# One decoder layer on one core: the order of the work ahead of and beside the first tile's experts

## The chip, the cores and the metric

The kernel runs on one core of one Trainium2 chip. The metric is the time of one execution on the device in microseconds (us), the median of several runs. The core's engines have queues of their own that run in order: TensorE (PE, with PEld for its weight loads), VectorE (DVE), ScalarE (ACT), GpSimd (POOL) and SyncE (SP, which only issues DMAs here). They meet in semaphores.

## The reference, cut to what matters

Sequence 512 (four tiles of 128 tokens), width 1024, everything in float32:

```python
hn = rms_norm(h, g_mix); proj = hn @ w_in                  # q, six k/v parts, gates, u, v, merge gates
o_nsa = nsa_attention(...)      # 8 heads: compressed blocks, selected blocks, window; all causal
o_gmlp = chunked_gmlp(u, v)     # inside 128-token chunks
h = h + (mg0 * (o_nsa @ w_nsa_out) + mg1 * (o_gmlp @ w_gmlp_out)) @ w_mix_out
h = h + memory_cross_attention(rms_norm(h, g_xattn), rms_norm(mem, g_mem), w_xq, w_xkv, w_xo)
hn = rms_norm(h, g_peer)        # PEER: 8 heads; the 16 best of 128 x 128 product keys
h = h + sum_e gate_e * gelu(hn . peer_u[e]) * peer_v[e]    # 128 experts per token
out = rms_norm(h, g_final)
```

Attention is causal, so the first 128 tokens need nothing of the later ones. The experts' rows (4 KB of peer_u and 4 KB of peer_v for each token and expert) are gathered from device memory: 128 tokens by one expert slot is one gather of 512 KB.

## The kernel before, in words

The four tiles are cut into two chunks (`CHUNKS`): chunk 0 is tile 0, chunk 1 is tiles 1 to 3. There are three stretches.

**Stretch A** (the loop over `FIRST`, and what each engine does ahead of it). All four tiles are normalised and turned, and all projections of `w_in` run for all four tiles at once, 512 columns wide (`cols`, `product`, L705; `rows`, L716 for what comes out by tokens). Then come the compression MLP (L764), gMLP, compressed attention and the keys and values of the memory tokens (`xk`, `xv`). The selected and the window branch give 64 units (tile, branch, head); `attend` works on three at a time: scores of unit i, transposes of the probabilities of i-2 (`PT_LAG`), output of i-4 (`O_LAG`, L855). Beside the units of tiles 1 to 3 lies the rest of chunk 0: merge products and gates (`y`), output projection (`mix`), norm (`nx`), cross-attention (`xq`, `xa`, `xo`) and norm (`np`), so that tile 0 is ready for its experts when the attention of tile 3 ends.

**Stretch B** (the loops over `G` in `range(ALL0)`, 64 groups): the experts of tile 0, two rows of U and two of V in a group. POOL issues one gather for each row (L615). VectorE does a dot product of 1024 with each row of U (`dots`, L1555), weighs (`weigh0`), and adds each row of V into `h` (`add_row0`, L1575). A head has 8 groups; in the fifth of them VectorE picks the 16 best of the next head (`topk0`), for which TensorE projects in the first (`project0`, L949). After the dots and adds of group G each engine goes through the list `BESIDE[G]`, which `interleaved` fills from the rest of chunk 1 (`y` to `np`) and then the expert projections `q1` and scores `s1` of the first three heads (`EARLY_HEADS`) and the first choice `t1` of tiles 1 to 3. It spreads them by a table of costs over groups 2 to 61; what is behind `t1` falls into groups 62 and 63.

**Stretch C**: the experts of tiles 1 to 3, 96 groups of four rows of U and four of V, where TensorE weighs and sums the rows of V (`mix1`, L1018) and the projections of heads 3 to 7 run in between (`project1`, L967). VectorE's first dot here waits for a copy of the input (`copy_hp1`) that ScalarE makes after all that stands in its lists of stretch B.

Weights come in 70 panels of 1 MB through four slots (`W`, `NSLOT`), one queue on SP in one order; a panel is loaded once the last result from the slot's panel before is done (`last_result`). Results of TensorE go through PSUM banks in turn, eight in A and six in B; a bank is used again after its last reader. Each engine runs the same items in the same order.

## Time and profile before

| | us |
|---|---|
| median of 3 runs | 2073.26 (2073.09 to 2081.83) |
| the profiled execution | 2075.64, span of its trace 2073.6 |
| TensorE busy | 1659.0 (80%) |
| VectorE busy | 1237.5 (60%) |
| ScalarE busy | 514.7 (25%) |
| POOL busy | 1036.4 (50%) |
| moved by DMA | 639.53 MB, 308 GB/s over the span |

The span is cut into 40 slices of 51.8 us; a digit is the busy share of a slice in tenths. "Busy" of TensorE is the time in which a matmul was in the pipe; float32 takes two passes, two entries in the trace, for each matmul. The mean of one entry is longer than its share of the busy time, since they overlap: the pitch is busy time over count.

### The profile page before, as it was taken

The numbers are of one execution on the slowest core, as the hardware profiler recorded it, in microseconds if no ns is written. First come the engines' busy times: TensorE is split into PE (matmuls) and PEld (weight loads), VectorE is DVE, ScalarE is ACT, GpSimd is POOL, SyncE is SP. The second block draws the span as 40 slices with busy tenths as digits, with TensorE's granted clock in tenths as the row PEclk, the third lists the DMA queues.
The fourth block names the chain that finished last, engine by engine and source line by source line (L and its number), as shares of the span: only waits on it lengthen the run. The fifth ranks groups of instructions, "written<-read, shape, count | busy, mean of one in ns | idle before, by whom it ended". The sixth has DMA issues, their size and how long they took to land.

```text
span 2073.6 us, 18168 instructions
## 1 busy us (share of the span) xinstructions
PE 1659.0 (80%) x5664; PEld 972.0 (47%) x5664; DVE 1237.5 (60%) x3151; ACT 514.7 (25%) x1203; POOL 1036.4 (50%) x1071
## 2 busy tenths in 40 slices
PE   7999999898889829573459998778777778778786
PEld 3586888677555715362234444333232333333232
DVE  1121342344759776879838666766676677667744
ACT  2030235343122121412113222322222122222211
POOL 0000000000646556546657777777777777777772
PEclk9989999899999959786679999999999898999998
DMA  6222133322888898868889999999999999999995
GB/s 260 73 91 102 61 119 139 160 82 104 339 325 309 335 354 325 306 216 315 299 308 378 420 420 420 419 419 420 420 419 420 419 419 420 420 419 420 419 420 205
DMA packets 163103, 639.53 MB, mean 308 GB/s; under 512 B 18368, under 2 KB 18624, under 8 KB 152000
## 3 DMA queue, kind: packets, MB, share of 16 engines
q0 software_dynamic: 147456, 536.94, 65.4%
q1 hardware_dynamic: 14400, 92.00, 11.6%
q10 hardware_dynamic: 1152, 9.44, 1.2%
q8 instruction: 46, 0.75, 0.1%
q14 instruction: 49, 0.40, 0.0%
HBM read 636.21 MB, written 2.10 MB: 308 GB/s over the span
## 4 chain that ended last, share of the span: by engine, by line
DMA 21%; POOL 10%; PE 9%; DVE 5%; issue 4%; ACT 1%; ACTq 0%; SPq 0%; DVEq 0%; POOLq 0%
DMA U<-peer_u_dram,row_no 13%; DMA V<-peer_v_dram,row_no 7%; PE bank L1018 6%; POOL U L615 5%; POOL V L615 5%; DVE U L1555 3%; PE bank L967 3%; DMA pw<-peer_w_dram 1%; PE bank L979 0%; DVE h L1644 0%; DVE hot L1533 0%; DVE hot L1531 0%; DVE sel L1535 0%; ACT L1041 0%; DVE h L1575 0%
## 5 line engine op out<-in xcount | busy, mean ns | idle before, releaser
L1018 PE MATMUL bank<-V,diag 128*128 128x512 f32 x1520 | 733.8, 640 | 180.7 <-DMA V<-peer_v_dram,row_no 179.8
L615 POOL DMA_INDIRECT V<-peer_v_dram,row_no x512 | 519.2, 1014 | 311.4 <-DVE h L1575 159.8
L615 POOL DMA_INDIRECT U<-peer_u_dram,row_no x512 | 504.0, 984 | 178.6 <-issue 129.6
L1555 DVE CUSTOM_DVE_ANT_0 U<-U,bank 128x1024 f32<-128x1024 f32 x384 | 445.8, 1217 | 244.1 <-DMA U<-peer_u_dram,row_no 216.1
L1018 PEld LDWEIGHTS bank<-V,diag 128*128 128x128 f32 x1520 | 302.7, 204 | 601.5 <-issue 355.8
L620 POOL COPY row_no<-eidx 128x16 uint32<-128x16 uint32 x32 | 9.2, 289 | 494.7 <-DVE eidx L1538 494.5
L705 PE MATMUL bank<-hnT,W 128*128 128x384 f32 (+2 forms) x736 | 215.3, 453 | 8.0 <-DVE yT L1439 6.3
L1555 DVE CUSTOM_DVE_ANT_0 U<-U,hp 128x1024 f32<-128x1024 f32 x128 | 156.3, 1221 | 30.1 <-DMA U<-peer_u_dram,row_no 29.9
L1575 DVE SCALAR_TENSOR_TENSOR h<-V,wgt,h 128x1024 f32<-128x1024 f32 x128 | 164.6, 1286 | 9.9 <-DMA V<-peer_v_dram,row_no 9.4
L705 PEld LDWEIGHTS bank<-hnT,W 128*128 128x128 f32 x736 | 123.3, 196 | 97.3 <-issue 64.1
L1204 ACT ACTIVATE diag<-ident,wgt 128x128 f32<-128x128 f32 x380 | 121.3, 390 | 116.3 <-PE bank L1018 106.7
L1244 ACT ACTIVATE gel<-dot 128x4 f32<-128x4 f32 x96 | 19.7, 205 | 472.6 <-DVE dot L1555 472.3
L967 PE MATMUL bank<-hnX,pw 128*128 128x384 f32 x256 | 96.9, 537 | 45.5 <-DMA pw<-peer_w_dram 24.8
L967 PEld LDWEIGHTS bank<-hnX,pw 128*128 128x128 f32 x256 | 53.4, 212 | 88.1 <-DMA pw<-peer_w_dram 26.5
L1214 ACT ACTIVATE gel<-dot 128x2 f32<-128x2 f32 x64 | 13.0, 203 | 262.6 <-DVE dot L1555 262.5
L1560 DVE TENSOR_TENSOR wgt<-gel,gate 128x4 f32<-128x4 f32 (+1 forms) x160 | 26.3, 164 | 83.8 <-ACT gel L1244 70.1
L716 PE MATMUL bank<-W,yT 128*128 128x256 f32 x256 | 61.9, 407 | 11.8 <-DMA W<-w_panels_dram 11.8
L705 PE MATMUL bank<-hnX,W 128*128 128x128 f32 (+1 forms) x256 | 59.9, 394 | 12.6 <-issue 12.6
L1110 ACT ACTIVATE pr<-sm,nmax 128x128 f32<-128x128 f32 (+3 forms) x64 | 35.9, 561 | 107.0 <-DVE nmax L1413 102.8
L716 PEld LDWEIGHTS bank<-W,yT 128*128 128x128 f32 x256 | 52.4, 206 | 20.2 <-issue 12.1
L716 PE MATMUL bank<-W,xoT 128*128 128x256 f32 x256 | 58.2, 389 | 0.7 <-DVE xoT L1475 0.7
L855 PEld LDWEIGHTS bank<-vsw,pt 128*128 128x128 f32 x320 | 42.2, 197 | 31.7 <-issue 30.2
(206 smaller groups left out, 1813.7 us busy)
## 6 DMA issues: line engine op xcount, KB each, us to landing
W<-w_panels_dram SPq DMA_DIRECT2D x70, 1024.0 KB, 6.8
pw<-peer_w_dram SPq DMA_DIRECT2D x8, 1152.0 KB, 8.1
pw<-peer_w_dram ACTq DMA_DIRECT2D x8, 1152.0 KB, 7.5
U<-peer_u_dram,row_no POOLq DMA_INDIRECT x512, 12.2
V<-peer_v_dram,row_no POOLq DMA_INDIRECT x512, 12.2
gain<-gains_dram SPq DMA_DIRECT2D x5, 512.0 KB, 9.9
h<-x_dram SPq DMA_DIRECT2D x4, 512.0 KB, 6.6
out_dram<-hp SPq DMA_DIRECT2D x4, 512.0 KB, 6.5
```

Source lines behind the costliest of these rows:

```text
L615: pool.indirect_dma_start(dst, None, table, bass.IndirectOffsetOnAxis(ap=row_no[:, slot, e:e + 1], axis=0)).then_inc(signal, 16)
L705: mm = pe.matmul(dst, w(k), act(k), start=(k == 0), stop=(k == k_tiles - 1))
L716: mm = pe.matmul(dst[:, n * 256:(n + 1) * 256], act(k), w[:, k, :], start=(k == 0), stop=(k == KD - 1))
L855: mm = pe.matmul(dst[:, 0:DK], pt[:, u % 3, kb * P:(kb + 1) * P], vsw[:, kb, br - 1, g * DK:(g + 1) * DK], start=(kb == 0), stop=(kb == t))
L967: mm = pe.matmul(bank[:, PROJ1, 0:N1 * P], pw[:, k, p * P:(p + 1) * P], hnX[1][:, k, :], start=(k == 0), stop=(k == KD - 1))
L1018: mm = pe.matmul(bank[:, OUT1[i] + n, :], diag1[:, g % 2, j, :], V1[g % VG][:, j, n * 512:(n + 1) * 512], start=(k == 0 and j == 0), stop= ...
L1110: act.activation(pr[:, i % 4, 0:n], sm[:, i % 3, 0:n], ACT.Exp, bias=nmax[:, i:i + 1], scale=DK_SCALE, accum_out=rsum[:, i:i + 1]).then_in ...
L1204: ins = act.activation(diag[:, slot, j, :], ident[:], ACT.Copy, scale=wgt[:, e0 + j:e0 + j + 1])
L1244: act.activation(gel[:, k * GE:(k + 1) * GE], dot[:, k * GE:(k + 1) * GE], ACT.Gelu)\
L1555: ins = dve.tensor_tensor_reduce(out=u_rows[j], in0=u_rows[j], in1=act_rows, scale=1.0, scalar=0.0, op0=ALU.mult, op1=ALU.add, accum_out=d ...
L1560: dve.tensor_tensor(wgt[:, es], gel[:, es], gate[:, slot, es], ALU.mult).then_inc(signal, 1)
L1575: dve.scalar_tensor_tensor(out=h[:, 0, :], in0=V0[:, G % VG0, j, :], scalar=wgt[:, e:e + 1], in1=h[:, 0, :], op0=ALU.mult, op1=ALU.add).th ...
```

## The change: the first tile alone, the other three tiles' whole work beside its experts

Stretch A is cut down to tile 0 and what needs no tile (keys and values of the memory, norms and turning of tiles 1 to 3). Chunk 0's projections, compression (7 of 31 blocks), attention and the layers behind it run 128 columns wide; its merge gates (`mg`) are computed ahead, beside the attention. All this for tiles 1 to 3 (`second_part`) goes in front of the old items of `interleaved`, with new costs, over groups 0 to 61, and each group's list is cut into four parts that stand between its dots and adds. Panels: the projections' fourteen are loaded a second time (84 in all); stretch A has five slots, the projections of chunk 1 three (0 to 2), then slot 5 is added, and `xo` again has three. Sizes and places of buffers change with it; stretch C and the tile's expert work keep their instructions, except that the last two of the eight rows of U loaded ahead for C wait for the last groups of B. The engines' `item` functions get the new keys (`q`, `kvc`, `ks`, `kw`, `vsw`, `gates`, `v`, `vn`, `hid`, `u`, `cmp`, `spatial`, `c`, `att`), with the instructions that stood in straight code.

```diff
+CMP_COLS = [(0, P // STRIDE - 1), (P // STRIDE - 1, NCMP)]
...
-BESIDE_FROM, BESIDE_GROUPS = 2, 62
+BESIDE_GROUPS = 62
...
-NSLOT = 4
...
+def projections(ch):
+    out = [("q", ch, c) for c in range(4)] + [("kvc", ch, c) for c in range(4)] + [("ks", ch), ("kw", ch)]
+    out += [("vsw", ch, t) for t in tiles_of(ch)] + [("gates", ch)] + [("v", ch, t) for t in tiles_of(ch)]
+    return out + [("hid", ch, 0), ("hid", ch, 1), ("vn", ch)] + [("u", ch, c) for c in range(4)]
+def norms(s):
+    return [("norm", s, i) for i in range(len(NORM_SETS[s]) + 2)]
+def compression(ch):
     n = CHUNKS[ch][1]
+    return [("spatial", ch, t) for t in tiles_of(ch)] + [("c", ch, i) for i in range(n + 2)]
+def attention(ch):
+    return [("att", ch, i) for i in range(PER_TILE * CHUNKS[ch][1] + O_LAG)]
+def memory_part(ch):
+    n = CHUNKS[ch][1]
+    x, p = norms(f"x{ch}"), norms(f"p{ch}")
+    out = [("mix", ch, 0, i) for i in range(n)]
+    out += [it for i in range(n) for it in (("mix", ch, 1, i), x[i])] + x[n:]
+    out += [("xq", ch, c) for c in range(KD)] + [("xa", ch, e) for e in range(XH * n + 3)]
+    out += [("xo", ch, 0, i) for i in range(n)]
+    return out + [it for i in range(n) for it in (("xo", ch, 1, i), p[i])] + p[n:]
...
-    cost = {"y": 12, "mix": 7, "nx": 2, "xq": 5, "xa": 3, "xo": 8, "np": 4, "q1": 4, "s1": 4, "t1": 20}
...
+def first_part():
+    cost = {"spatial": 2, "c": 4, "xk": 4, "xv": 7, "att": 3, "mg": 4, "norm": 3}
+    mem = norms("mem")
+    out = norms("mix0") + projections(0)
+    at = out.index(("gates", 0))
+    out = out[:at] + mem[:2] + out[at:] + mem[2:] + [("cmp", 0)]
+    out += spread(compression(0), [("xk", 0, c) for c in range(KD)], cost)
+    fill = [("xv", 0, j, t) for j in range(2) for t in range(NM)]
+    fill = spread(fill, norms("mix1"), cost)
+    out += spread(attention(0), spread([("mg", 0, c) for c in range(KD)], fill, cost), cost)
+    return out + [("ot", 0, 0)] + [("y", 0, c) for c in range(KD)] + memory_part(0)
+def second_part():
+    out = projections(1) + [("cmp", 1)] + compression(1) + attention(1)
+    return out + [("ot", 1, t) for t in tiles_of(1)] + [("y", 1, c) for c in range(KD)] + memory_part(1)
+FIRST, SECOND = first_part(), second_part()
+def interleaved():
+    cost = {"q": 6, "kvc": 6, "ks": 6, "kw": 6, "vsw": 4, "gates": 6, "v": 8, "vn": 5, "hid": 8, "u": 6, "cmp": 2,
+            "spatial": 3, "c": 6, "att": 3, "ot": 2, "y": 17, "mix": 8, "norm": 4, "xq": 6, "xa": 3, "xo": 8,
+            "q1": 6, "s1": 2, "t1": 18}
+    seq = list(SECOND)
+    for hd in range(EARLY_HEADS):
+        seq += [("q1", hd, 0), ("q1", hd, 1), ("s1", hd, 0), ("s1", hd, 1)] + ([("t1", 0)] if hd == 0 else [])
+    total = sum(cost[i[0]] for i in seq[:seq.index(("t1", 0)) + 1])
+    done, out = 0, [[[] for _ in range(4)] for _ in range(ALL0)]
+    for it in seq:
+        at = min(4 * ALL0 - 1, done * 4 * BESIDE_GROUPS // total)
+        out[at // 4][at % 4].append(it)
+        done += cost[it[0]]
+    q1 = next(g for g in range(ALL0) if any(("q1", 0, 0) in part for part in out[g]))
+    assert q1 > (PH - 2) * NG0 + max(TOPK_AT, SCORES_AT, PROJECT_AT)
+    return out
...
+def panel_turns():
+    turns = [(p, i % 5) for i, p in enumerate(first)]
+    n_own = sum(p[0] in ("q", "kvc", "kT", "vsw", "v", "w1k", "w1v", "u") for p in second)
+    turns += [(p, i % 3) for i, p in enumerate(second[:n_own])]
+    merges = [p for p in second if p[0] == "merge"]
+    for p in second[n_own:]:
+        if p[0] in ("nsa_out", "gmlp_out"):
+            turns.append((p, 0 if p[0] == "nsa_out" else 1))
+        elif p[0] == "merge":
+            turns.append((p, (2, 5)[merges.index(p) % 2]))
+    rest = [p for p in second[n_own:] if p[0] not in ("nsa_out", "gmlp_out", "merge")]
+    turns += [(p, (0, 1, 2, 5)[i % 4] if p[0] != "xo" else i % 3) for i, p in enumerate(rest)]
+    seen, last, out = [0] * 6, [None] * 6, []
+    for p, s in turns:
+        out.append((p, s, seen[s], last[s]))
+        seen[s] += 1
+        last[s] = used[p]
...
+        W = [at(f"W{s}", [P, 2048], kb) for s, kb in enumerate((40.25, 48.25, 56.25, 112, 120, 136))]
...
+            for i, (name, s, turn, before) in enumerate(turns):
+                if name == ("nsa_out", 0, 0):
+                    need(sp, ("turn", norm_no("mem", NM - 1), 1))
+                    sp.dma_start(pw[:], peer_w[0]).then_inc(pw_loaded, 16)
+                if s == 5 and turn == 0:
+                    sp.wait_ge(ot_ready, NT)
+                    sp.wait_ge(og_ready, NT)
                 if before:
+                    need(sp, before)
+                sp.dma_start(W[s][:, :], w_panels[SOURCE[name[0], name[2]]]).then_inc(panel_loaded[s], 16)
+                if i == 4:
+                    gain(1)
+                if i == 9:
+                    for t in range(1, NT):
+                        tile(t)
+                    gain(2)
+                    gain(3)
...
+                    if g == 1 and j == 2:
+                        pool.wait_ge(dots0_done, (ALL0 - 2) * GE0)
                     u_row(g, j)
...
             for G in range(ALL0):
+                beside(BESIDE[G][0])
+                beside(BESIDE[G][1])
+                act.wait_ge(dots0_done, (G + 1) * GE0)
+                act.activation(gel[:, e:e + GE0], dot[:, e:e + GE0], ACT.Gelu).then_inc(gelu0_done, 1)
+                beside(BESIDE[G][2])
+                if hd + 1 < PH and k == PROJECT_AT:
+                    copy_query0(hd + 1)
+                if hd + 1 < PH and k == TOPK_AT:
+                    next_head0(hd + 1)
+                    soft(hd + 1)
+                beside(BESIDE[G][3])
 
...
                         dots([U0[G % UG0][:, j, :]], hp0[:], k * GE0 + j, dots0_done)
+                        if j == 0:
+                            beside(BESIDE[G][0])
                     if G:
                         add_row0(G - 1, j)
+                    if G < ALL0:
+                        if j == 0:
+                            beside(BESIDE[G][1])
                 if G == ALL0:
                     break
+                beside(BESIDE[G][2])
                 if hd + 1 < PH and k == TOPK_AT:
                     topk0(hd + 1)
...
+                beside(BESIDE[G][3])
```

## Rows read from the trace of the kernel before

**Rows 1.** Windows: length, busy us of each engine, granted clock, DMA share, GB/s

```profile
0.00:490.00 490.00, 466.09 (x2373) 351.67 (x2374) 137.26 (x531) 144.58 (x329) 3.99 (x15) 0.94 0.33 123
490.00:1054.00 564.00, 385.94 (x1509) 270.19 (x1508) 438.15 (x914) 133.15 (x255) 306.92 (x271) 0.82 0.80 298
1054.00:2074.00 1020.00, 806.99 (x1784) 350.19 (x1784) 662.09 (x1707) 237.00 (x620) 725.47 (x786) 0.93 0.99 403
```

**Rows 2.** Windows again, shorter stretches, same columns

```profile
0.00:16.00 16.00, 5.09 (x29) 4.65 (x30) 6.32 (x10) 9.69 (x17) 3.35 (x14) 1.00 0.83 339
...
520.00:675.00 155.00, 137.59 (x463) 83.27 (x461) 115.30 (x223) 35.78 (x59) 87.60 (x80) 0.94 0.87 328
735.00:775.00 40.00, 3.35 (x15) 2.55 (x13) 30.95 (x70) 7.36 (x14) 19.54 (x17) 0.50 0.96 368
824.00:896.00 72.00, 38.95 (x141) 25.88 (x139) 63.52 (x151) 30.30 (x62) 38.51 (x36) 0.74 0.79 285
991.00:1083.00 92.00, 47.39 (x132) 26.71 (x132) 55.26 (x104) 11.33 (x29) 53.39 (x47) 0.74 0.82 300
```

**Rows 3.** Groups by line and shape, TensorE, 0 to 490: busy us, mean ns

```profile
L705 PE MATMUL bank<-hnT,W 128*128 128x128 f32 x256 | 32.0, 286 | 0.4 <-DMA W<-w_panels_dram 0.4
L764 PE MATMUL bank<-blk,W 128*128 128x62 f32 x128 | 21.1, 348 | 1.7 <-DMA W<-w_panels_dram 1.7
L855 PE MATMUL bank<-vsw,pt 128*128 128x64 f32 x275 | 44.2, 290 | 2.3 <-issue 2.3
```

**Rows 4.** The same groups, TensorE, 490 to 1054

```profile
L705 PE MATMUL bank<-hnT,W 128*128 128x384 f32 x256 | 85.5, 493 | 6.3 <-DVE yT L1439 6.3
L716 PE MATMUL bank<-W,yT 128*128 128x256 f32 x192 | 44.8, 398 | 8.5 <-DMA W<-w_panels_dram 8.5
```

**Rows 5.** The same groups, VectorE, 521 to 1054

```profile
L1575 DVE SCALAR_TENSOR_TENSOR h<-V,wgt,h 128x1024 f32<-128x1024 f32 x128 | 164.6, 1286 | 9.9 <-DMA V<-peer_v_dram,row_no 9.4
L1555 DVE CUSTOM_DVE_ANT_0 U<-U,hp 128x1024 f32<-128x1024 f32 x128 | 156.3, 1221 | 30.1 <-DMA U<-peer_u_dram,row_no 29.9
```

**Rows 6.** Timeline 484 to 524: start us, us, engine, line, op [idle before it]

```profile
486.82 1.04 ACT L1040 ACTIVATE hp<-h 128x1024 f32<-128x1024 f32 x1
489.87 1.28 DVE L1292 SCALAR_TENSOR_TENSOR hp<-h,rinv,gain 128x1024 f32<-128x1024 f32 x1
491.07 0.68 DVE L1409 CUSTOM_DVE_ANT_0 sm<-bank,causal 128x512 f32<-128x512 f32 x1
492.45 0.68 DVE L1409 CUSTOM_DVE_ANT_0 sm<-bank,causal 128x512 f32<-128x512 f32 x1
504.09 3.81 PE L949 MATMUL bank<-hnX,pw 128*128 128x128 f32 x32 [0.95 <-issue]
509.12 0.50 DVE L1495 MAX8 hv<-bank 128x8 f32<-128x128 f32 x2 [6.92 <-PE bank L957]
517.57 0.23 DVE L1543 TENSOR_SCALAR gate<-ex,pst 128x16 f32<-128x16 f32 x1
518.00 1.12 POOL L615 DMA_INDIRECT U<-peer_u_dram,row_no  x1 [0.29 <-POOL row_no L620]
```

**Rows 7.** Weight panels' DMAs, before 490 and after 521: KB, us to landing

```profile
W<-w_panels_dram SPq DMA_DIRECT2D x50, 1024.0 KB, 4.9
...
W<-w_panels_dram SPq DMA_DIRECT2D x20, 1024.0 KB, 8.8
```

**Rows 8.** Timeline of TensorE, 975 to 1100

```profile
990.83 8.16 PE L967 MATMUL bank<-hnX,pw 128*128 128x384 f32 x16 [1.22 <-DVE hnX L1304]
999.57 5.43 PE L967 MATMUL bank<-hnX,pw 128*128 128x384 f32 x16 [0.58 <-ACT pq L1191]
1063.31 7.78 PE L967 MATMUL bank<-hnX,pw 128*128 128x384 f32 x16 [9.74 <-DMA pw<-peer_w_dram]
```

**Rows 9.** Timeline of VectorE and of POOL where the last stretch begins

```profile
1081.82 1.22 DVE L1555 CUSTOM_DVE_ANT_0 U<-U,bank 128x1024 f32<-128x1024 f32 x1 [28.00 <-ACT bank L1239]
...
1083.32 0.94 POOL L615 DMA_INDIRECT U<-peer_u_dram,row_no  x1 [15.04 <-DVE dot L1555]
```

More of the change, by code:

```diff
@@ new lines, in panels_of @@
+def panels_of(it):
+    k, ch, i = it[0], it[1], it[2] if len(it) > 2 else 0
+    if k in ("q", "kvc", "u", "xq"):
+        return [(k, ch, i // 2)]
+    if k in ("ks", "kw"):
+        return [("kT", ch, 0)]
+    if k == "vsw":
+        return [(k, ch, 0)]
+    if k == "v":
+        return [(k, ch, 0), (k, ch, 1)]
+    if k == "hid":
+        return [(("w1k", "w1v")[i], ch, j) for j in range(2)]
+    if k == "xk":
+        return [("xkv", ch, i // 2)]
+    if k == "xv":
+        return [("xkv", ch, 4 + 2 * i + j) for j in range(2)]
+    if k == "mg":
+        return [("merge", ch, i)]
+    if k == "y":
+        out = [("nsa_out", ch, i // 4), ("gmlp_out", ch, i // 4)]
+        return out if ch == 0 else out + [("merge", ch, i)]
+    if k in ("mix", "xo"):
+        return [(k, ch, 2 * i + j) for j in range(2)]
+    return []
@@ L218, in spread @@
+SOURCE = {}
+for key, n in (("q", 2), ("kvc", 2), ("kT", 1), ("vsw", 1), ("v", 2), ("w1k", 2), ("w1v", 2), ("u", 2), ("xkv", 8),
+               ("nsa_out", 2), ("gmlp_out", 2), ("merge", 8), ("mix", 4), ("xq", 4), ("xo", 4)):
+    for j in range(n):
+        SOURCE[key, j] = len(SOURCE)
 def spread(a, b, cost):
     def price(it):
-        return cost[it[1] if it[0] == "item" else it[0]]
+        return cost[it[0]]
     out, total_a, total_b = [], sum(map(price, a)), sum(map(price, b))
@@ L249, in first_part @@
-    return out + [("ot", t) for t in range(1, NT)]
-FIRST = first_part()
+    cost = {"spatial": 2, "c": 4, "xk": 4, "xv": 7, "att": 3, "mg": 4, "norm": 3}
[6 more added lines that the diff above has]
+    fill = spread(fill, norms("mix1"), cost)
@@ new lines, in panel_turns @@
+def panel_turns():
+    used = {}
+    for part in (FIRST, SECOND):
+        for it in part:
+            for p in panels_of(it):
+                used[p] = results(it)[-1]
+    names = list(used)
+    first, second = [p for p in names if p[1] == 0], [p for p in names if p[1] == 1]
+    turns = [(p, i % 5) for i, p in enumerate(first)]
[14 more added lines that the diff above has]
+        last[s] = used[p]
+    return out
@@ L255, in at_least, with psum_turns @@
+def psum_turns():
+    out, last, used = {}, [None] * 8, [0] * 8
+    for part, banks in ((FIRST, 8), (SECOND, 6)):
+        for i, n in enumerate(n for it in part for n in results(it)):
+            b = i % banks
+            out[n] = (b, used[b], last[b])
+            used[b] += 1
+            last[b] = n
+        if banks == 8:
+            last_before = list(last)
+    return out, last_before, last
 def at_least(eng, sem, value):
@@ L751, in _, with hidden @@
-            filled(mm, ("gates",))
-            for t in range(NT):
-                rows(("v", t), lambda k: hnT[:, k, t * P:(t + 1) * P], ("v", 0), 0)
-            for i, name in enumerate(("w1k", "w1v")):
-                pe.wait_ge(blk_ready, 8 * (i + 1))
+                product(name or it, lambda k: w[:, k, c % 2 * P:(c % 2 + 1) * P], act, KD, width)
+            def hidden(ch, i):
+                lo, hi = CMP_COLS[ch]
+                pe.wait_ge(blk_ready, 16 * ch + 8 * (i + 1))
                 w = []
-                for j in range(2):
-                    has_panel(pe, (name, j))
-                    w.append(panel((name, j), BLOCK // 4, HID))
-                dst = begin(("hid", i))
+                for name in panels_of(("hid", ch, i)):
+                    has_panel(pe, name)
+                    w.append(panel(name, BLOCK // 4, HID))
+                dst = begin(("hid", ch, i))
@@ L1576, in add_row0, with beside @@
                                          in1=h[:, 0, :], op0=ALU.mult, op1=ALU.add).then_inc(row0_added, 1)
+            def beside(part):
+                for it in part:
+                    if it[0] == "t1":
+                        topk1(it[1])
+                    elif it[0] not in ("q1", "s1"):
+                        item(it)
             topk0(0)
```

1063 lines of the change are left out of this document (494 added, 569 removed).

## The prediction

> **What bounds the kernel now.** I read the windows of the three stretches first. In A, to 490 us, TensorE is busy 466 of 490 us and nothing else is near that: A is bound by TensorE [rows 1]. In B TensorE is busy 386 of 564 us and VectorE 438: VectorE leads, with some 110 us of waits in its own order, and TensorE idles 178 us. C moves 403 GB/s with the DMA engines at 0.99: it is bound by the gathers and by nothing that this change touches [rows 1]. So the change carries TensorE work from a full stretch into one that has 178 us of TensorE room and 126 of VectorE's. It removes no product; it only fills idle time. The shorter windows show what this room is made of. From 520 to 675 the items `y` run and TensorE is busy 138 of 155: no room. From 735 to 775, between the norm `x` and `xq`, it is busy 3 of 40, at a granted clock of 0.50; in cross-attention (824 to 896) 39 of 72; from 991 to 1083, with the first expert projections, 47 of 92 [rows 2]. The room is latency of chains, paced by VectorE's experts, more than free time.
>
> **Costs of one piece.** A pass of TensorE is busy time over count: 128 columns 32.0/256 = 0.125 us, 62 columns with two panels (`hid`) 21.1/128 = 0.165, short ones (L855) 44.2/275 = 0.161 [rows 3]; 384 columns 85.5/256 = 0.334, 256 columns 44.8/192 = 0.233 [rows 4]. A group of tile 0's experts costs VectorE 2 dots of 1.22 and 2 adds of 1.29 [rows 5], with the weighing about 5.2 us; a choice of 16 takes from 509.12 to 517.8, 8.7 us [rows 6], once in 8 groups, so 1.1: 6.3 us a group.
>
> **Stretch A after the change.** Passes of 128 columns: 14 projection outputs x 16, 8 gate pairs x 32, 16 outputs of `y` x 8, 8 of `xq` x 16 = 736, 92 us. Of 256 columns: `vsw` 16, `v` 32, `xk` 128, `xv` 128, `mix` 64, `xo` 64 = 432, 101 us. `hid` 128 passes, which a narrower block doesn't shorten, 21 us. Everything short (16 attention units, turns, scores, compressed attention, cross-attention) some 284 passes, 46 us. Sum 260 us, against 466. What isn't covered: the start, 11 of the first 16 us [rows 2]; behind `mix` and behind `xo` nothing else is left to fill the norm, and from ScalarE's square at 486.82 to the end of the norm at 491.15 is 4.3 us, with an add of 0.7 ahead and a copy behind 5 to 6 each time, 11; TensorE's restart after idling, where 16 passes took 8.16 instead of 5.43 us, 2.7 twice [rows 6, 8]; two panels late at 4.9 us each [rows 7], 10; hand-overs in `ot`, `y`, `xa` and ScalarE's load in attention, 15 as an estimate. Together 52, so the norm of tile 0 ends at 312 us (bounds: 285 with little more than start and norms, 340 with all of this half as long again), where it now ends at 491.15. The panels don't bound it: 46 of them at 4.9 us, even one after the other, are 225 us. From the norm to the first gather now 27 us pass, of which 13 are the rest of tile 3's attention ahead of the projection at 504.09; from there to the gather at 518.00 it is 13.9 us [rows 6]. That rest goes; turning and copying stay, 2.7 as an estimate. First gather at 312 + 2.7 + 13.9 = 329, 189 us earlier.
>
> **Stretch B after the change.** The cost table says which item meets which groups. Its sum up to `t1` is 749 over 62 groups, 12.1 each: projections 147 (12.2 groups), compression 41 (3.4), attention 156 (12.9), `y` 136 (11.3), `mix` to the last norm 229 (19), first expert head 34. In each part both engines must finish, and since TensorE can be only six banks ahead, and VectorE not at all, the part lasts as long as the slower one.
> - Projections: 224 passes of 384 columns 75, 144 of 256 columns 34, gates 48 short passes 8, `hid` 21, one `project0` 4.5 [rows 3, 4, 6]: 142. VectorE has 12.2 x 6.3 = 77 and some 16 of its own: TensorE decides. Two panels come late by the slots: with three, `w1k`'s second panel must wait for the last `v`, and `w1v`'s second for the first `hid`. A panel lands in 8.8 us beside the gathers [rows 7]: 17.6. With 2 us from the gather to TensorE's start, 161.
> - Compression: VectorE 3.4 x 6.3 = 21 and about 15 of its own, with ScalarE's exponentials waited for inside an item: 36 at least, 45 taken, 55 at most.
> - Attention: two units follow each other on VectorE after 1.38 us at the widest tile [rows 6]; I take 1.3 for all 48, 62 us, and 12.9 x 6.3 = 81: 143. TensorE needs about 2.2 a unit, 108 with `project0`: VectorE decides. With the turning of the outputs 145.
> - `y`: the window 520 to 675 has 138 us of TensorE for the same eight items, about one `project0` in it [rows 2]; now 139, a second pair of output panels that waits for the first, 8.8, and start and end 3: 151. VectorE has 11.3 x 6.3 + 13 = 84.
> - `mix` to `np`: `mix` and `xo` 192 passes each, 90; `xq` 128 at 0.334, 43; the 15 items of `xa` now lie in 3.7 groups instead of 8.2, and 72 us [rows 2] become 3.7 x 6.3 plus some 19, 43; turning 8; two or three `project0` 12: 196. Late panels at the start of `mix` and, since `xo` has three slots, at its second half, 17.6; the gap between `mix` and `xq`, 40 us now with seven groups' steps in between, shrinks to about 8; hand-overs 3: 224. VectorE has 19 x 6.3 + about 40 = 160.
>
> Sum 161 + 45 + 145 + 151 + 224 = 726 us from the first gather to the first expert projection of tiles 1 to 3, which so starts at 1055; now it starts at 990.83 [rows 8], 473 after the gather. Even with no gap anywhere it is 142 + 36 + 143 + 139 + 196 = 656. With 189 us gained ahead and 4 behind, the point of no gain is 473 + 193 = 666.
>
> One rule of the Trainium skill bears on the late panels. The landing rows are 4.9 us without gathers and 8.8 us with them [rows 7]. The page "DMA: Bandwidth & Descriptors", section "Anatomy of one DMA — SWDGE (gpsimd) path", fits a DMA (on the software path) as about 2.0 us plus bytes over 436 GB/s, which would be an estimate of 4.4 us for a panel; the row without gathers is close to it, the other twice that. By the page's figure the five late panels of B would cost 22 instead of 44 us. I go by the row.
>
> **The end of B and C.** From the first expert projection to C's first dot it now takes 91 us, to 1081.82, at which VectorE had waited 28.00 us for ScalarE's copy [rows 8, 9]. The chain is two projections and a score per head, about 18 us, with 9.74 us for the next weights between heads [rows 8]; three heads make 73. The denser lists bring it near that, 72: 19 us less. But the copies of head 1 and 2 now stand ahead of the last two Gelus on ScalarE, so tile 0's last adds, for which POOL holds back the V rows of C, end 7 us before that dot, where POOL now has all buffers full and idles 15.04 us [rows 9]. That is about 12 gathers of 0.52 MB fewer on hand, at C's 403 GB/s [rows 1] 15 us. Left over: 4 us less.
>
> **Sum.** -189 (A) + 253 (B, 726 for 473) - 4 = +60. The span goes from 2073.6 to 2134, a profiled execution to 2136. The median of the runs is 2.4 below the profiled one: 2133 us, 2.9% slower.
>
> **Rivals.**
> 1. *The idle time is really filled* (the other side). The panels land before they are asked for, norms and hand-overs find the other engine ready, and A ends at its low bound, the first gather at 302, 216 us earlier; B takes 656, 183 more; with the 4 us of the end that is -37, about 2036. For it: TensorE was 95% busy in A with such items mixed. Against it: the parts of B have slots and chains that wait by construction. It decides where B's length is under 666 us with A as I sum it, or under 690 with the gather at 302.
> 2. *It comes out even*: over 50 of the 70 us of gaps in B are covered, B takes 660 to 675 with A as summed: 2068 to 2083, taken as 2075.
> 3. *The chains lock* (slower still). With VectorE's item of attention tied to ScalarE's exponential, two table loads a group and TensorE's transposes, each of the 52 steps waits 1.2 us more: +62, about 2195. For it: VectorE waited 28 us for ScalarE at the end, and B idles 178 us on TensorE now [rows 1, 9]. Against: three units of slack, about 8 us, between a score and its use.
>
> That stretch A doesn't shrink has no chance of its own, since its products and not its panels set it.
>
> **How the numbers follow.** Chances: the sum above 0.58, rival 1 0.18, rival 2 0.10, rival 3 0.14. Less than 0.5% can't be told from no change for this kernel. Faster 0.18, within 0.5% 0.09, slower 0.73. The likeliest case by itself spans 2090 to 2180 (A 285 to 340 is -27 to +28, compression 36 to 55 is -9 to +10, and the gaps of B, 70 us, from 50 to 90); the range reaches towards rivals 1 and 3: 2050 to 2195.
>
> **What would show it.** First gather between 302 and 357 us; windows of B after it with TensorE near 90% in the projections and in `y` and near 70% in attention, with VectorE full there; gaps of TensorE on weight panels ahead of the two `hid`, the fifth `y`, the first `mix` and the second half of `xo`; the first L967-like projection 650 to 780 us after the gather; C unchanged in rate and length. If VectorE never waits for TensorE in the projections, or the gather comes after 370, the sum is wrong.

## The result, and the profile after

The changed kernel takes 2096.62 us (median of 4 runs, 2095.48 to 2100.37), the kernel before 2073.18 on the same chip (4 runs, 2067.05 to 2081.83): ratio 1.0113, interval 1.0074 to 1.0152. It is slower by 1.1%, or 23 us. The forecast was 2133, 60 us slower, with a range of 2050 to 2195: the direction came true, the size is about a third. The profiled execution took 2095.75, its span 2094.0, 20.4 us more than before.

The page after; the first rows are busy us and share of the span by engine, then the granted clock of TensorE in 40 slices:

```profile
PE 1738.1 (83%) x6032; PEld 1057.7 (51%) x6032; DVE 1237.7 (59%) x3167; ACT 539.4 (26%) x1232; POOL 1024.8 (49%) x1072
PEclk9799989775569999798889999899989999898999
DMA packets 165123, 654.27 MB, mean 312 GB/s; under 512 B 18592, under 2 KB 18848, under 8 KB 152224
```

The digits 5, 5, 6 of the clock (slices 10 to 12, 471 to 628 us) lie in the compressed attention and, from 495 on, the attention of tiles 1 to 3. The windows of the new stretches answer to [rows 1]; columns as there:

```profile
0.00:295.00 295.00, 260.05 (x1634) 238.38 (x1635) 69.74 (x250) 82.89 (x177) 4.42 (x17) 0.92 0.53 205
295.00:1033.00 738.00, 636.37 (x2528) 449.58 (x2527) 470.30 (x1138) 211.90 (x416) 274.86 (x250) 0.83 0.66 234
...
1102.00:2094.00 992.00, 797.03 (x1740) 344.31 (x1740) 662.82 (x1707) 234.06 (x614) 716.45 (x778) 0.92 1.00 409
```

TensorE is now busy 636 of 738 us in B, where it was busy 386 of 564: the work was carried over, and B grew with it. Four timeline rows mark the seams; they answer to [rows 6, 8, 9]:

```profile
295.14 1.12 POOL L661 DMA_INDIRECT U<-peer_u_dram,row_no  x1 [0.29 <-POOL row_no L666]
...
1033.24 7.44 PE L1012 MATMUL bank<-hnX,pw 128*128 128x384 f32 x16 [1.26 <-DVE hnX L1361]
...
1095.34 0.94 POOL L661 DMA_INDIRECT V<-peer_v_dram,row_no  x1 [15.56 <-DVE h L1626]
...
1101.79 1.22 DVE L1606 CUSTOM_DVE_ANT_0 U<-U,bank 128x1024 f32<-128x1024 f32 x1 [7.22 <-ACT bank L1294]
```

| stretch | before | forecast | after | after minus before |
|---|---|---|---|---|
| start to first gather | 518.0 | 329 | 295.1 | -222.9 |
| first gather to first expert projection of tiles 1 to 3 | 472.8 | 726 | 738.1 | +265.3 |
| from there to C's first dot | 91.0 | 72 | 68.6 | -22.4 |
| C's first dot to the end | 991.8 | 1007 | 992.2 | +0.4 |

The sum is +20.4, the difference of the spans. The parts of B, from a second row of windows:

```profile
295.00:390.00 95.00, 95.00 (x394) 69.70 (x394) 54.49 (x121) 13.74 (x29) 41.26 (x40) 0.97 0.76 280
390.00:429.00 39.00, 29.27 (x142) 28.97 (x141) 9.63 (x16) 0.93 (x5) 9.07 (x9) 0.57 0.66 251
...
495.00:650.00 155.00, 150.61 (x610) 99.06 (x609) 125.96 (x412) 88.02 (x186) 56.67 (x53) 0.67 0.54 176
...
661.00:805.00 144.00, 135.46 (x452) 82.36 (x452) 75.25 (x143) 32.65 (x48) 47.09 (x43) 0.97 0.65 237
```

And what TensorE waited for inside and between them (the wait stands in brackets):

```profile
395.95 13.86 PE L786 MATMUL bank<-blk,W 128*128 128x48 f32 x64 [4.57 <-DMA W<-w_panels_dram]
414.97 13.86 PE L786 MATMUL bank<-blk,W 128*128 128x48 f32 x64 [5.16 <-DMA W<-w_panels_dram]
...
661.12 4.21 PE L754 MATMUL bank<-qT,W 128*128 128x384 f32 x6 [9.29 <-ACT qT L1186]
...
734.05 4.28 PE L754 MATMUL bank<-qT,W 128*128 128x384 f32 x8 [5.10 <-DMA W<-w_panels_dram]
...
805.37 29.50 PE L764 MATMUL bank<-W,yT 128*128 128x256 f32 x128 [3.69 <-DMA W<-w_panels_dram]
...
863.42 1.97 PE L747 MATMUL bank<-ident,xn 128*128 128x128 f32 x8 [13.42 <-DVE xn L1347]
...
1001.87 19.22 PE L764 MATMUL bank<-W,xoT 128*128 128x256 f32 x80 [3.99 <-DMA W<-w_panels_dram]
```

Projections 157 us (161 forecast), compression 43 (45), attention from 495 to 661 166 (145), `y` 144 (151), `mix` to the last norm 228 (224).

The 9.29 us ahead of `y` stand against ScalarE, but ScalarE itself waited for VectorE:

```profile
660.19 0.31 ACT L1225 ACTIVATE ex<-best,pst 128x16 f32<-128x16 f32 x1 [4.71 <-DVE pst L1574]
...
660.50 0.58 ACT L1186 ACTIVATE qT<-bank 128x512 f32<-128x512 f32 x1
```

The copy of `qT` stands behind the exponential of tile 0's next choice of 16, which VectorE works on from 654.57 to 663.2. The forecast had spread such a choice as 1.1 us over each group; here it falls as one block where TensorE has nothing else to do.

The other 12 of the 21 us over the forecast lie inside the attention. Windows of 20 us:

```profile
510.00:530.00 20.00, 19.17 (x64) 12.50 (x65) 18.36 (x68) 14.12 (x37) 9.77 (x9) 0.54 0.71 238
530.00:550.00 20.00, 20.00 (x56) 11.27 (x55) 15.70 (x49) 10.36 (x23) 6.54 (x6) 0.50 0.55 178
550.00:570.00 20.00, 18.43 (x56) 11.39 (x55) 18.98 (x73) 9.31 (x20) 5.06 (x5) 0.50 0.51 171
570.00:590.00 20.00, 20.00 (x63) 12.76 (x63) 13.27 (x47) 10.26 (x23) 5.27 (x7) 0.50 0.55 182
590.00:610.00 20.00, 20.00 (x75) 14.04 (x75) 9.32 (x27) 7.30 (x15) 3.74 (x4) 0.57 0.33 106
610.00:630.00 20.00, 20.00 (x112) 12.59 (x111) 18.62 (x60) 15.25 (x29) 8.50 (x8) 1.00 0.47 145
```

From about 512 to 605 TensorE is granted half its clock (the 1.2 GHz level) while it is busy 18 to 20 of every 20 us. VectorE, which should have been the slower one, is busy only 9 to 16 us in three of these windows; in the other two it is nearly full (the one from 550 holds a choice of 16), and again behind 610, where the clock is back. One unit in the slow stretch, scores, output, transposes, as the timeline of TensorE has it:

```profile
552.28 1.65 PE L860 MATMUL bank<-ksT,qT 64*128 64x384 f32 x2
553.85 1.54 PE L870 MATMUL bank<-vsw,pt 128*128 128x64 f32 x6
555.19 0.85 PE L878 MATMUL bank<-ident,pr 128*128 128x128 f32 x3
```

It repeats after 3.69 us (555.97). In the kernel before, the same item of the widest tile, at full clock beside cross-attention instead of experts:

```profile
486.07 1.12 PE L845 MATMUL bank<-kwT,qT 64*128 64x512 f32 x2
487.12 1.10 PE L855 MATMUL bank<-vsw,pt 128*128 128x64 f32 x8
488.07 0.61 PE L863 MATMUL bank<-ident,pr 128*128 128x128 f32 x4
```

It repeats after 2.53 us, although it has a third more columns. The same widest item at half clock, in the first experiment below, takes 4.75 us (from 609.66 to 614.42). The forecast took 2.2 us a unit for TensorE and 3.0 for VectorE with its experts (143 us over 48 units); at 3.69 TensorE is the slower one.

### The profile page after: what moved, and what is told of

It is laid out like the page before. It is cut to its first block, busy times and chain, and to the rows that moved or that the text cites. A ratio compares the mean times of both kernels' runs of the same rounds, so it can differ in the third digit from the quotient of the medians.

```text
span 2094.0 us, 18978 instructions
## 1 busy us (share of the span) xinstructions
PE 1738.1 (83%) x6032; PEld 1057.7 (51%) x6032; DVE 1237.7 (59%) x3167; ACT 539.4 (26%) x1232; POOL 1024.8 (49%) x1072
## 4 chain that ended last, share of the span: by engine, by line
PE 50%; DMA 24%; DVE 10%; POOL 8%; issue 5%; ACT 2%; SPq 0%; ACTq 0%; DVEq 0%; POOLq 0%
PE bank L754 19%; DMA V<-peer_v_dram,row_no 12%; DMA U<-peer_u_dram,row_no 8%; PE bank L764 8%; PE bank L1062 7%; POOL U L661 4%; POOL V L661 4%; DVE U L1606 4%; PE bank L1012 3%; PE bank L860 3%; PE bank L786 3%; PE bank L870 2%; DMA W<-w_panels_dram 2%; DMA pw<-peer_w_dram 2%; PE bank L994 1%
## 5 line engine op out<-in xcount | busy, mean ns | idle before, releaser
L661 POOL DMA_INDIRECT V<-peer_v_dram,row_no x512 | 512.2, 1000 | 581.6 <-DVE h L1626 442.9
L754 PE MATMUL bank<-hnT,W 128*128 128x128 f32 (+1 forms) x960 | 218.7, 390 | 0.8 <-issue 0.8
L754 PEld LDWEIGHTS bank<-hnT,W 128*128 128x128 f32 x960 | 150.6, 198 | 65.0 <-issue 3.3
L870 PEld LDWEIGHTS bank<-vsw,pt 128*128 128x128 f32 x320 | 54.4, 247 | 41.7 <-issue 40.3
L870 PE MATMUL bank<-vsw,pt 128*128 128x64 f32 x320 | 63.6, 344 | 2.2 <-ACT pt L1144 1.2
L764 PE MATMUL bank<-W,yT 128*128 128x256 f32 x256 | 57.6, 387 | 4.5 <-DMA W<-w_panels_dram 3.7
L786 PE MATMUL bank<-blk,W 128*128 128x14 f32 (+1 forms) x256 | 52.8, 382 | 9.7 <-DMA W<-w_panels_dram 9.7
L786 PEld LDWEIGHTS bank<-blk,W 128*128 128x128 f32 x256 | 52.6, 320 | 10.1 <-issue 10.0
```

The lines of the kernel that those rows point to most:

```text
L661: pool.indirect_dma_start(dst, None, table, bass.IndirectOffsetOnAxis(ap=row_no[:, slot, e:e + 1], axis=0)).then_inc(signal, 16)
L754: mm = pe.matmul(dst, w(k), act(k), start=(k == 0), stop=(k == k_tiles - 1))
L764: mm = pe.matmul(dst[:, n * 256:(n + 1) * 256], act(k), w[:, k, :], start=(k == 0), stop=(k == KD - 1))
L786: mm = pe.matmul(cols_c, w[k // 8][:, k % 8, c * P:(c + 1) * P], blk[:, i, k, :, lo:hi], start=(k == 0), stop=(k == BLOCK // 2 - 1))
L870: mm = pe.matmul(dst[:, 0:DK], pt[ch][:, (u - u0) % 3, kb * P:(kb + 1) * P], vsw[:, kb, br - 1, g * DK:(g + 1) * DK], start=(kb == 0), sto ...
```

## The experiments

My theory after the comparison: the attention of tiles 1 to 3 is long because TensorE is at its lower clock there; the end came out better than forecast because the 15 us for fewer rows gathered ahead (the prefetch term) were nothing, and shorter than before because the lists got denser. Rivals: the parts of attention are long because VectorE has too many groups of experts beside them, or because items wait in the four-part order. Ratios are to the kernel before on the same chip, with their intervals.

**Fewer groups of experts beside attention.** Changed kernel with

```diff
-            "spatial": 3, "c": 6, "att": 3, "ot": 2, ...
+            "spatial": 3, "c": 6, "att": 2, "ot": 2, ...
```

> The changed kernel with one number of the planner's table altered: an attention item of the later tiles counts 2 instead of 3, so that the 52 items meet about 9.5 groups of the first tile's experts instead of 12.9, and all other items more. Theory (each part of the stretch lasts as long as the slower engine, and in attention that is VectorE): attention falls from 156 us by 3.4 groups of 6.3 us, to about 135, the other parts have TensorE as the slower engine and don't grow; the whole about 20 us less, 2076. Rival (attention is set by TensorE at the half clock granted there, 0.50 from 530 to 590 us): attention stays at 150 or more, the whole is within 5 us of 2096. Second rival: the other parts grow by what attention loses, no change either, with attention shorter in the trace.

Measured 2083.22 us, ratio 1.0052 (1.0026 to 1.0078), 13 us less than the changed kernel. But the attention is no shorter. It runs from 493.90 until its first outputs are turned at 660.85, where it was 495.21 to 648.93: 13 us longer. Windows of this kernel:

```profile
530.00:550.00 20.00, 20.00 (x58) 11.75 (x58) 13.93 (x49) 9.77 (x23) 6.15 (x6) 0.50 0.35 108
...
610.00:630.00 20.00, 20.00 (x58) 11.84 (x57) 9.46 (x30) 8.79 (x16) 3.74 (x4) 0.50 0.26 83
...
495.00:650.00 155.00, 149.24 (x481) 92.60 (x479) 100.94 (x353) 73.20 (x159) 38.72 (x36) 0.55 0.37 121
```

TensorE is busy 18 to 20 of 20 us at 0.50 from 510 until 630, VectorE 101 of 155 us in all. That is against the rival of VectorE: it had room, and giving it more shortened nothing. So it went as the first rival says for the attention, but not for the whole. What was gained lies behind: no 9.3 us wait for ScalarE's copy (0.69 now), and with fewer groups spent before them the later parts come sooner to the first expert projection, 1021.80 for 1033.24.

**The prefetch term.** Kernel before, with the V rows of stretch C held back until the copies for head 2 are nearly done:

```diff
+            pool.wait_ge(sc_copied, 2 * EARLY_HEADS - 2)
+            pool.wait_ge(proj1_done, 2 * EARLY_HEADS - 1)
             for g in range(NGRP):
```

> The kernel before, with one wait more: POOL issues the first V rows of the last stretch only when the first projection of the third early head is done, about 10 us ahead of the stretch's first dot instead of 25. That is the missing head start of the changed kernel alone. By my prediction's term, 12 gathers fewer on hand cost 15 us: 2088. Rival: nothing is lost, since in the kernel before POOL then idles 15 us on full buffers and TensorE sets the pace of the first groups: within 4 us of 2073.

Measured 2073.2 us, ratio 1.0018 (0.9987 to 1.0048): no change. POOL's first V row of C and VectorE's first dot:

```profile
1068.30 0.93 POOL L615 DMA_INDIRECT V<-peer_v_dram,row_no  x1 [15.73 <-PE bank L969]
...
1078.24 1.22 DVE L1557 CUSTOM_DVE_ANT_0 U<-U,bank 128x1024 f32<-128x1024 f32 x1 [27.71 <-ACT bank L1241]
```

The rows start 10 us ahead of the dot instead of 24 (1057.41 before, after which all buffers were full), and the end doesn't move. In the changed kernel they start 6 us ahead, and C is no longer there either. The first 37 us of C, in the kernel before and in the changed one:

```profile
1083.00:1120.00 37.00, 33.94 (x92) 17.35 (x92) 35.08 (x109) 13.00 (x32) 24.96 (x27) 0.92 0.93 347
...
1102.00:1139.00 37.00, 29.83 (x80) 15.44 (x81) 31.79 (x102) 11.91 (x27) 26.24 (x29) 0.86 1.02 409
```

The last number is the rate in GB/s. With the buffers full the gathers ran at 347 here; without them they run at 409, in the kernel of this experiment too, and catch up. My 15 us for "12 gathers fewer on hand" were a price for something that costs nothing here.

**Only the end, in the kernel before.** Nothing of tile 0's split; the projections of heads 1 and 2, which stood in groups 62 and 63, spread:

```diff
+    for g in (62, 63):
+        out[g] = []
+    for g, part in ((59, [("q1", 1, 0)]), (60, [("q1", 1, 1), ("s1", 1, 0)]), (61, [("s1", 1, 1)]),
+                    (62, [("q1", 2, 0)]), (63, [("q1", 2, 1), ("s1", 2, 0), ("s1", 2, 1)])):
+        out[g] = out[g] + part
```

> The kernel before, with the early expert heads 1 and 2 spread over groups 59 to 63 instead of all in groups 62 and 63; nothing else. Theory (the changed kernel's end of the stretch is 22 us shorter only by where these items stand): the last stretch's first dot comes near 1060 us instead of 1082, the whole 18 to 22 us less, about 2053. Rival (the last stretch's length depends on what was gathered ahead): the first dot is earlier, but the stretch longer by 10 to 15 us, the whole 2063 to 2068.

Measured 2055.87 us, ratio 0.9921 (0.9891 to 0.9951), 16 us by the ratio: faster than both kernels. The 18.32 us for which TensorE waited for ScalarE's `pq` ahead of head 1's second projection in the kernel before (at 1042.24) are gone:

```profile
985.30 7.88 PE L972 MATMUL bank<-hnX,pw 128*128 128x384 f32 x16 [1.22 <-DVE hnX L1309]
...
1036.53 7.88 PE L972 MATMUL bank<-hnX,pw 128*128 128x384 f32 x16 [7.17 <-DMA pw<-peer_w_dram]
...
1055.15 1.22 DVE L1560 CUSTOM_DVE_ANT_0 U<-U,bank 128x1024 f32<-128x1024 f32 x1 [7.22 <-ACT bank L1244]
```

From the first projection to the first dot it is 70 us instead of 91, the same as in the changed kernel (68.6). Of these 21 us the ratio shows 16. So what the change gains at the end doesn't need the rest of it.

**The other way round.** Changed kernel, with heads 1 and 2 back in the last parts of groups 62 and 63:

```diff
+    out[62], out[63] = [[] for _ in range(4)], [[] for _ in range(4)]
+    out[62][3] = [("q1", 1, 0), ("q1", 1, 1)]
+    out[63][3] = [("s1", 1, 0), ("s1", 1, 1), ("q1", 2, 0), ...
```

> The changed kernel with heads 1 and 2 put back behind the adds of groups 62 and 63, as the kernel before has them; nothing else. Theory: 15 to 20 us of the end come back, 2112 to 2116. Rival: the end was shorter for another reason, no change from 2096.

Measured 2099.3 us, ratio 1.0124 (1.0093 to 1.0155), 3 us over the changed kernel and within its interval. First projection 1034.70, first dot 1105.74, 71.0 us: though the heads are late, the end is as short as before this edit. The longest wait for `pq` is 1.49 us. So in the changed kernel it isn't the place of heads 1 and 2 that matters. The lists offer a reason, which no run tests by itself: head 0 begins in group 59 instead of 55, so that fewer groups' work lies between it and head 1. My expectation that the lateness would bring back the 18 us was wrong.

**The clock by itself.** Changed kernel, with products that nobody reads ahead of each score of tiles 1 to 3 (three, two, one), of 256 columns each:

```diff
+                    for _ in range((0, 3, 2, 1)[t] if ch else 0):
+                        pe.matmul(dst[:, 0:256], ident[:], kT[:, 0:256], start=True, stop=True)
```

> The changed kernel with work added that nobody reads: ahead of each score of the later tiles' attention TensorE multiplies the unit matrix with 256 columns of keys into the same bank, three times for tile 1, two for tile 2, once for tile 3 (96 products, 192 passes of 256 columns, 41 us at 0.213 us a pass, twice that at the half clock). Theory (attention lasts 156 us because TensorE is granted 0.50 there for most of it, and full clock would make VectorE the slower engine): with the wider passes in between the granted clock stays near 1.0, and attention gets shorter in spite of the added work, 140 to 148 us; the whole 2080 to 2090. Rival (the clock is no cause, or doesn't follow the columns): attention grows by 40 to 80 us, the whole 2130 or more.

Measured 2102.89 us, ratio 1.0152 (1.0104 to 1.02): 6 us over the changed kernel with intervals that overlap, and 41 us of products added (96 of them, of two passes of 0.21 us). I had expected 2080 to 2090. Half of the theory holds. The clock does rise:

```profile
495.00:650.00 155.00, 150.33 (x738) 102.49 (x738) 118.93 (x388) 81.96 (x176) 51.88 (x49) 0.91 0.51 165
```

0.91 instead of 0.67, and 738 passes instead of 610 in the same 155 us. But the time won went into the products added; the outputs are turned at 658.49 instead of 648.93. In this kernel, then, a higher clock made the attention no shorter.

**Clock and fewer groups together.** The two edits above in one kernel:

> The kernel of e1 (an attention item counts 2) with the same added products. Theory: with full clock VectorE has 9.5 groups of 6.3 us and 62 us of its own, 122, TensorE about 108 plus 41: attention 145 to 150 us against 165 in e1, the whole 2063 to 2070. Rival (clock no cause): 165 plus 40 to 80 us, the whole over 2120.

Measured 2067.36 us, ratio 0.9979 (0.9956 to 1.0001), the same as the kernel before and 15 us under the first experiment by the ratios, which has 41 us of products less to do:

```profile
610.00:630.00 20.00, 20.00 (x124) 14.04 (x123) 12.40 (x41) 9.31 (x19) 2.81 (x3) 1.00 0.29 100
...
495.00:650.00 155.00, 149.07 (x769) 101.54 (x770) 114.98 (x396) 80.07 (x179) 43.19 (x41) 0.96 0.43 137
```

Turned at 646.54 for 660.85, first expert projection at 1004.28 for 1021.80. The two kernels differ by the unread products alone, so this is the cleanest evidence that the lower clock costs time in the attention. It doesn't price the whole of the loss, since the products take time too. An estimate from the windows of 155 us says why the same products pay here and not there. The clock rises from 0.55 to 0.96, which is 0.41 x 155 = 64 us of full clock, against 41 us of products; in the kernel with cost 3 it rises from 0.67 to 0.91, 37 us, which the products use up.

**Lighter and more even filling.** With attention cost 2, and two, one and no products ahead of the scores of tiles 1, 2 and 3 (the light filling), or two ahead of each (the even one):

> As e6 (an attention item of the later tiles counts 2), with the added products cut to two for tile 1, one for tile 2 and none for tile 3: 48 products, 96 passes, 20 us instead of 41. In e6 TensorE is busy 20 of 20 us over most of attention at full clock, so it is the slower engine there. Theory (attention is now as long as TensorE's work at full clock): 15 to 20 us less attention if the clock stays at 1.0, about 135 us against 153; the whole 2048 to 2056. Rival (with fewer wide passes the granted clock falls to 0.50 again): attention back at 165, the whole 2075 to 2083.

> As e6 (an attention item of the later tiles counts 2), with two added products ahead of every score of tiles 1 to 3: 96 as in e6, evenly spread instead of 3, 2 and 1. In e9, with 2, 1 and 0, the granted clock fell to 0.50 inside tile 2, where TensorE had idled 6 of 20 us, and stayed there though TensorE was busy 20 of 20 us. Theory (the added passes hold the clock, and their sum sets the length): as e6, attention about 153 us and the whole 2063 to 2072, with the granted clock at 1.0 for all of tile 2. Rival (e6 was a matter of where the clock happened to fall): anything from 2065 to 2085, with a stretch at 0.50.

Measured 2080.28 us, ratio 1.0041 (1.0028 to 1.0054), and 2073.51, ratio 1.0011 (0.999 to 1.0032). The first of them missed the 2048 to 2056 of its theory and came where its rival had put it. One window before the fall of the clock, one at it, and two behind:

```profile
530.00:550.00 20.00, 20.00 (x104) 12.11 (x101) 18.36 (x73) 13.78 (x30) 7.91 (x8) 1.00 0.58 190
550.00:570.00 20.00, 14.26 (x47) 8.87 (x46) 16.02 (x56) 8.33 (x19) 3.19 (x5) 0.60 0.36 133
570.00:590.00 20.00, 20.00 (x57) 11.94 (x55) 7.62 (x29) 5.40 (x15) 0.84 (x2) 0.50 0.17 53
...
610.00:630.00 20.00, 20.00 (x62) 12.68 (x61) 9.98 (x30) 8.98 (x16) 3.74 (x4) 0.50 0.33 106
```

With the 5.7 us of idle in the window from 550 the clock falls to 0.50 and stays there until 630, though TensorE then never idles. (It idles because VectorE is in a choice of 16 and the next softmax stands behind it.) In the second kernel the same window has 4.5 us of idle for the same reason and the clock falls too, but within some 10 us it comes back:

```profile
550.00:570.00 20.00, 15.55 (x69) 10.04 (x69) 17.31 (x71) 7.96 (x19) 2.39 (x3) 0.82 0.46 163
570.00:590.00 20.00, 20.00 (x100) 13.60 (x100) 13.09 (x45) 10.04 (x24) 3.98 (x5) 0.93 0.34 106
```

By the ratios the light filling keeps 2 us of the 15, the even one 8.

**The panels before `hid`.** Changed kernel with another order of projections:

```diff
+    if ch:
+        out += [("hid", ch, 0)] + [("vsw", ch, t) for t in tiles_of(ch)] + [("gates", ch), ("hid", ch, 1)]
+        return out + [("u", ch, c) for c in range(4)] + [("v", ch, t) for t in tiles_of(ch)] + [("vn", ch)]
```

> The changed kernel with the projections of the later tiles in another order: the compression's hidden layer is split around the slice of selected and window values, and v comes last, so that no weight panel is asked for before its slot has been free for a whole item. Theory (late panels cost 9.7 us there and are a part of the stretch's path): 5 to 10 us less, less some 6 for the layer norm that now stands ahead of the spatial product: 2088 to 2096. Rival: the stretch takes the same time, since VectorE's and ScalarE's order decides: 2096 or more, with the waits elsewhere.

Measured 2095.74 us, ratio 1.0127 (1.008 to 1.0174): no change. The waits on panels fall from 9.7 us to 2.5, but TensorE idles 7.3 ahead of the gMLP's product instead, whose norm is now late. Attention starts at 492.6 for 495.2.

**All three together** (cost 2, three, two, one products, this order):

> The changed kernel with all three: an attention item counts 2, the added products, the new order of projections. If the parts add, as the sum by parts says: the result of e6 plus what e7 gives, 2055 to 2066, under the kernel before. Rival: gains of one part are lost in the next, 2075 or more.

Measured 2069.67 us, ratio 0.9986 (0.9964 to 1.0008): the same as without the new order, since that gave nothing by itself either. The 2055 to 2066 I expected were missed.

**The grain.** Changed kernel, all items of a group in its last part:

```diff
-        out[at // 4][at % 4].append(it)
+        out[at // 4][3].append(it)
```

> The changed kernel with all items of a group in its fourth part, behind the dots, adds and the choice, as the kernel before has them; the same items meet the same groups. Theory (the chains of attention, norms and cross-attention need VectorE's and ScalarE's answer between TensorE's steps, and a group's experts in one piece hold them up): attention and the stretch from the mixing product to the last norm grow together by 20 to 50 us, the projections and the gated products, where TensorE is far ahead, not: 2115 to 2145. Rival (only the sums of the two engines count, not the grain): within 6 us of 2097.

Measured 2103.36 us, ratio 1.0141 (1.0125 to 1.0157), 7 us over the changed kernel, with intervals that overlap; I had expected 2115 to 2145. In attention it costs 21 us (its last outputs are turned at 672.17 for 651.18). TensorE waits more, 10.93 us of it at the end for VectorE:

```profile
495.00:650.00 155.00, 142.67 (x565) 92.13 (x564) 118.48 (x394) 84.52 (x178) 52.53 (x49) 0.67 0.50 171
```

Half of the 21 us comes back, since `y` no longer waits 9.3 us for ScalarE; the first expert projection is at 1042.29, 9 us late.

**The end once more, spread wider.** Kernel before with the lists filled up to group 59 instead of 61 and heads 1 and 2 over groups 57 to 63:

```diff
-BESIDE_FROM, BESIDE_GROUPS = 2, 62
+BESIDE_FROM, BESIDE_GROUPS = 2, 60
+    for g in range(ALL0):
+        out[g] = [it for it in out[g] if it[0] not in ("q1", "s1") or it[1] == 0]
+    for g, part in ((57, [("q1", 1, 0)]), (58, [("q1", 1, 1), ("s1", 1, 0)]), (59, [("s1", 1, 1)]),
+                    (61, [("q1", 2, 0)]), (62, [("q1", 2, 1), ("s1", 2, 0)]), (63, [("s1", 2, 1)])):
+        out[g] = out[g] + part
```

> The kernel before with its items beside the first tile's experts over groups 2 to 59 instead of 2 to 61, and heads 1 and 2 spread over groups 57 to 63. In e3 the last stretch's first dot came at 1055 us, after VectorE had waited 7 us. Theory (the path is now the chain of the early heads; with its start two groups, about 14 us, sooner the wait goes, but not more than the wait, since then VectorE's experts decide): the first dot at about 1048, the whole 5 to 8 us under e3, 2048 to 2052. Rival (the items before are on the path too and are only squeezed): the same as e3, 2056.

Measured 2055.96 us, ratio 0.9918 (0.9888 to 0.9948), the same as with groups 59 to 63, where I had expected 2048 to 2052. The projections start 11 us earlier than there (974.56), and yet the first dot is no earlier; what it waits for is another thing:

```profile
1057.48 1.22 DVE L1560 CUSTOM_DVE_ANT_0 U<-U,bank 128x1024 f32<-128x1024 f32 x1 [8.49 <-DMA U<-peer_u_dram,row_no]
```

The chain of heads is no longer the last: by the profile it is a gathered row of U. Spreading more brings nothing.

## Why the prediction was right or wrong

Right was the direction and its reason: no product is removed, TensorE's work moves beside experts, and B grows by more than A shrinks. The sum was +60 and is +20. The four differences are 34 us (A), -12 (B), 3 (chain at the end) and 15 (C), together 40. So the steps that made the forecast three times too large are two terms for delays that the run covers: in A the late panels and hand-overs, 25 us where the trace shows next to nothing, and in C the 15 us for gathers not on hand, where it shows 0. A third step, which engine sets the attention, was wrong the other way by 21 us. That the time lies in the span of 2090 to 2180 given for the likeliest case is in part luck: A lies outside its bound, and the attention makes up for some of it.

- **Stretch A** (forecast 329, measured 295, under the 302 given as the low bound). The passes were sized within 12 us: TensorE is busy 248 us up to 276, forecast 260; `hid` takes 25.0 instead of 21 and a 256-column pass 28.5/128 = 0.223 instead of 0.233. The step that failed is the uncovered time: 52 forecast, 28 found; the norm of tile 0 ends at 276.8 and not at 312. TensorE waited 15.6 us for the first norms and 5.2 for the last, but the two late panels (10) and "hand-overs and ScalarE's load" (15) are nearly nothing: the waits on panels are 0.8 us in all, each other wait at most 1.5. These 15 were an estimate without a row. From the norm to the gather it is 18.4 us, forecast 16.6.

The waits of TensorE in A: us in total, how many, and the longest:

```profile
PE bank L747 <- DVE xn L1347: 15.6, 2, 10.4
PE bank L747 <- DVE hp L1347: 5.2, 1, 5.2
...
PE bank L979 <- DVE xpn L1529: 1.5, 1, 1.5
...
PE bank L754 <- DMA W<-w_panels_dram: 0.8, 1, 0.8
```

- **Projections, compression, `y`, `mix` to the norm**: 4, 2 and 7 us too long and 4 too short. All five gaps on panels stand where they were named, and the gap between `mix` and `xq`, 8 us in the forecast, is 13.42. But the five on panels are 4.57, 5.16, 5.10, 3.69 and 3.99 us, 22.5 in all and not 44. The landing row wasn't off by that much (median 7.6 us in B for 8.8 in [rows 7]). The wait is the landing less what TensorE still has to do: ahead of the first `hid` it had 3.7 us of tile 0's projection. The Trainium skill's page "DMA: Bandwidth & Descriptors" (section "Anatomy of one DMA — SWDGE (gpsimd) path"), whose figure would have made the five late panels 22 us by an estimate, comes out at the measured sum, yet not for its reason: the landings of B are at 7.6 us, not at the 4.4 that its figure gives for a panel. What the panels gave back in the projections, `hid` took: 27.7 us for 21, at a clock of 0.57.
- **Attention**: this step was wrong. Its premise "VectorE decides" failed for most of the stretch. TensorE was put down at 2.2 us a unit, from rows at full clock [rows 3, 6], and near 70% busy with VectorE full. For some 90 us it was granted 0.50 and needed 3.69 us and more a unit, so that it is busy 97% of the stretch and VectorE 81%. Until the outputs are turned it is 156.6 us instead of 145, and the wait behind the choice of 16 adds 9.3. With attention cost 2 the clock is shown as a cause: freeing VectorE shortened nothing, and adding unread products made that kernel 15 us faster. In the changed kernel itself only the windows say so; the same products there won nothing. The 12 us over the forecast are thus put down to the clock by argument, the 9.3 by the trace. The profile before had the sign: [rows 2] show 0.74 in cross-attention and 0.50 where TensorE has little to do. The forecast used it nowhere but in two restarts.
- **The end**: the chain of heads was sized at 72 and took 68.6; right, and the first experiment with spread heads shows it in the kernel before alone (70 us). Its reason held only in part: with the heads put back late the changed kernel kept its short end (71.0). The 15 us for fewer gathers on hand were wrong: held back until 10 us ahead of the dot they changed nothing, since they then run at 409 GB/s where they had run at 347. C is 992 us long in both kernels.
- **Rivals**: none came in as named. The half of rival 1 that is about A did (panels and hand-overs covered: 295, even under its 302), the half that is about B did not. Rival 3 put 62 us on the chains between engines in the attention; of such waits the trace shows the 9.3 behind a choice of 16. Rival 2's time of 2075 is reached only with fewer groups beside attention and unread products (2067 to 2074).

What stays open: the price of the clock in the changed kernel, since no run there has the higher clock without added work. And what makes the clock rise and fall is shown as it went, not explained.

## What to carry to other kernels

Work moved beside a paced stretch keeps its instructions, but not its clock: size each part by the slower engine with TensorE's passes at the lower level too, and see if the order of the two engines then turns round. Before a large regrouping is built for its sum, look for the part of it that can be had alone: here a gain of 16 us (ratio 0.9921) was in the placing of two expert heads alone. A price for a late panel is the landing less the work that still lies ahead of the wait, and rows fetched later cost nothing as long as the first use waits for something else and the transfers behind have room to catch up (347 to 409 GB/s here).

## What the runs showed of the hardware

The granted clock of TensorE stayed at 0.50 (1.2 GHz) from 515 to 605 us in the changed kernel and from 510 to 630 in the one with attention cost 2, while the engine was busy 18 to 20 of 20 us. In the changed kernel it fell between 510 and 515 us, after TensorE had been busy 3.6 of the 5 us before, and rose again between 605 and 610, in a run of 32 passes of 128 columns (`project0`). In the light filling it fell with 5.7 us of idle. The Trainium skill, page "TensorE: Matmul & The Clock Gate" (section "What's actually happening"), has the array's clock set by how busy TensorE has recently been, 1.2 GHz when idle and 2.4 when busy; by that rule alone these windows would stand at 1.00. The measurement decides: busy in the trace wasn't enough here, while the same stretch with attention cost 2 and unread products between the passes stood at 0.96. And adding 41 us of work made that kernel 15 us faster, from 1.0052 to 0.9979.
